# Reading the moving operand of every matmul, and writing its PSUM columns, in alternating runs of its two halves

## The diff under test

Each operand of `mm3` that has columns (the PSUM destination, the high and the low moving part) is given a three-dimensional access pattern: column `j*W/2 + i*run + e` is visited in the order i, j, e. For 512 columns that is 16 columns of the first half, 16 of the second, the next 16 of the first, and so on (32 runs); for 256 columns the runs have 4 columns (64 runs). Destination and moving operand are permuted alike, so each product lands where it did. The stationary operand, the number of matmuls and the bytes are as before.

```diff
         def _(pe):
+            def crossed(ap):
+
+                run = 16 if ap.shape[-1] == SEQ else 4
+                return ap.rearrange("p (j i e) -> p i j e", j=2, e=run)
+
             def mm3(dst, st, st_lo_part, mv_, mv_lo_part, start, stop, shared=False):
 
-                nc.tensor.matmul(dst, st, mv_, start=start, stop=False, skip_group_check=shared)
-                nc.tensor.matmul(dst, st, mv_lo_part, start=False, stop=False, skip_group_check=shared)
-                return nc.tensor.matmul(dst, st_lo_part, mv_, start=False, stop=stop, skip_group_check=shared)
+                to, hi, lo = crossed(dst), crossed(mv_), crossed(mv_lo_part)
+                nc.tensor.matmul(to, st, hi, start=start, stop=False, skip_group_check=shared)
+                nc.tensor.matmul(to, st, lo, start=False, stop=False, skip_group_check=shared)
+                return nc.tensor.matmul(to, st_lo_part, hi, start=False, stop=stop, skip_group_check=shared)
```

## The program it belongs to

```python
def hybrid_mixer(x, w_in, b_in, ...):
    z = x @ w_in + b_in
    z_pool, z_lru, z_b, z_c, z_h, z_gate = jnp.split(z, SPLIT_POINTS, axis=-1)
    y_pool = multiscale_pool(z_pool, pool_w, pool_scale)
    y_lru = rg_lru(z_lru, ...) @ lru_w_out
    y_conv = gated_short_conv(z_b, z_c, z_h, sconv_w, sconv_w_out)
    gates = jax.nn.sigmoid(z_gate).reshape(bsz, s, N_BRANCH, D_MODEL)
    merged = (gates[:, :, 0] * y_pool + gates[:, :, 1] * y_lru
              + gates[:, :, 2] * y_conv)
    return merged @ w_mix_out
...
def reference(x, mem, ...):
        mix = hybrid_mixer(x, ...)
        x = layer_norm(ALPHA * x + mix, ln_g[l, 0], ln_b[l, 0])
        xa = memory_cross_attention(x, mem, xa_w_q[l], xa_w_k[l], xa_w_v[l], xa_w_o[l])
        x = layer_norm(ALPHA * x + xa, ln_g[l, 1], ln_b[l, 1])
        ff = swiglu(x, ffn_w_gate[l], ffn_w_up[l], ffn_w_down[l])
        x = layer_norm(ALPHA * x + ff, ln_g[l, 2], ln_b[l, 2])
```

## Baseline

| what | value |
|---|---|
| time, median of 2 runs | 1010.5 us |
| span of the profiled execution | 1002.9 us |
| TensorE matmul (PE) busy | 985.7 us, 98% |
| TensorE weight load (PEld) busy | 904.5 us, 90% |
| VectorE (DVE) busy | 752.3 us, 75% |
| ScalarE (ACT) busy | 513.3 us, 51% |
| DMA, mean | 119 GB/s |
| granted TensorE clock, mean | 0.997 |

### Profiler output for the unedited kernel

How to read it: one execution, slowest core, us unless ns; L and a number is a source line. 1 busy time by engine, 2 the same in 40 slices (tenths; PEclk the granted TensorE clock), 3 DMA queues, 4 the chain that set the end, 5 groups by cost and what they waited for, 6 DMA issues and landing times.

```text
span 1002.9 us, 15939 instructions
## 1 busy us (share of the span) xinstructions
PE 985.7 (98%) x6604; PEld 904.5 (90%) x6604; DVE 752.3 (75%) x942; ACT 513.3 (51%) x721; POOL 17.2 (2%) x28
## 2 busy tenths in 40 slices
PE   8999999999999999999999999999999999999997
PEld 8988889898999998888899998899999999988995
DVE  5979798796999876364775554589988888796656
ACT  6673846657475673123554443366555554652432
POOL 1000000000000000000000000000000000000110
PEclk9999999999999999999999999999999999999999
DMA  8143433415334354235163331223434332252432
GB/s 310 50 131 122 143 110 121 132 43 189 105 110 124 106 161 134 83 106 210 43 210 126 126 118 51 85 80 106 133 104 127 102 110 84 103 192 85 110 80 84
DMA packets 96935, 119.07 MB, mean 119 GB/s; under 512 B 3404, under 2 KB 88032, under 8 KB 96864
## 3 DMA queue, kind: packets, MB, share of 16 engines
q1 hardware_dynamic: 92464, 106.97, 32.8%
q0 software_dynamic: 4256, 11.04, 3.8%
q10 hardware_dynamic: 144, 0.05, 0.0%
HBM read 111.23 MB, written 5.24 MB: 116 GB/s over the span
## 4 chain that ended last, share of the span: by engine, by line
PE 85%; DVE 6%; ACT 5%; issue 2%; DMA 1%; POOL 0%; DVEq 0%; ACTq 0%; POOLq 0%
PE ps L975 28%; PE ps L977 28%; PE ps L976 28%; PE ps L1004 1%; DVE wl L2233 1%; DVE wl L2434 1%; DMA xnat<-p 1%; ACT wh L1665 1%; ACT wh L1609 1%; DVE o L2421 1%; DVE v L2283 0%; DMA xnat<-q_sum 0%; PE ps L1292 0%; PE ps L1016 0%; ACT gates L1813 0%
## 5 line engine op out<-in xcount | busy, mean ns | idle before, releaser
L975 PE MATMUL ps<-xT_h,wh 128*128 128x256 f32 (+1 forms) x512 | 170.0, 332 | 2.1 <-DVE wl L2233 1.6
L976 PE MATMUL ps<-xT_l,wh 128*128 128x256 f32 (+1 forms) x512 | 169.2, 330 | 0.0
L977 PE MATMUL ps<-xT_h,wl 128*128 128x256 f32 (+1 forms) x512 | 169.1, 330 | 0.0
L2434 DVE TENSOR_TENSOR wl<-raw,wh 128x1024 fp32r<-128x1024 f32 x75 | 91.2, 1223 | 57.6 <-ACT wh L1665 57.4
L1665 ACT ACTIVATE wh<-raw 128x1024 fp32r<-128x1024 f32 x75 | 78.5, 1057 | 101.8 <-PE ps L977 67.4
L975 PEld LDWEIGHTS ps<-xT_h,wh 128*128 128x128 f32 x512 | 96.1, 188 | 12.0 <-issue 2.0
L976 PEld LDWEIGHTS ps<-xT_l,wh 128*128 128x128 f32 x512 | 96.6, 189 | 9.2
L977 PEld LDWEIGHTS ps<-xT_h,wl 128*128 128x128 f32 x512 | 96.2, 188 | 9.5
L975 PE MATMUL ps<-xa,wh 128*128 128x256 f32 x368 | 101.9, 277 | 0.4 <-DVE xa L2168 0.4
L976 PE MATMUL ps<-xa,wh 128*128 128x256 f32 x368 | 101.6, 276 | 0.0
L977 PE MATMUL ps<-xa,wl 128*128 128x256 f32 x368 | 101.6, 276 | 0.0
(11 more groups left out here) (347 smaller groups left out, 2620.9 us busy)
## 6 DMA issues: line engine op xcount, KB each, us to landing
raw<-in_w_in SPq DMA_DIRECT2D x42, 512.0 KB, 3.8
raw<-in_ffn_w_gate SPq DMA_DIRECT2D x20, 512.0 KB, 4.0
wx<-in_w_in SPq DMA_DIRECT2D x16, 512.0 KB, 4.8
raw<-in_ffn_w_down SPq DMA_DIRECT2D x7, 1024.0 KB, 5.1
gb<-in_ffn_w_up SPq DMA_DIRECT2D x10, 512.0 KB, 3.8
raw<-in_ffn_w_up SPq DMA_DIRECT2D x10, 512.0 KB, 4.5
raw<-in_lru_w_out SPq DMA_DIRECT2D x8, 512.0 KB, 3.4
raw<-in_sconv_w_out SPq DMA_DIRECT2D x8, 512.0 KB, 3.3
```

Of the source, the lines that this page charges most:

```text
L975: nc.tensor.matmul(dst, st, mv_, start=start, stop=False, skip_group_check=shared)
L976: nc.tensor.matmul(dst, st, mv_lo_part, start=False, stop=False, skip_group_check=shared)
L977: return nc.tensor.matmul(dst, st_lo_part, mv_, start=False, stop=stop, skip_group_check=shared)
L2434: nc.vector.tensor_tensor(w_slot(wl, phase, n).rearrange("p (k n) -> p k n", k=4), src, w_slot(wh, phase, n).rearrange("p (k n) -> p k n", ...
```

## Timing with the edit

New time over old: 1.0655, so slower.

The kernel became slower: 1074.52 us (median of 2 runs, 1074.47 to 1074.57) against 1010.5 us, a ratio of 1.0655 with a 95% interval of 1.0539 to 1.0771. The profiled execution has a span of 1072.7 us, 69.8 us more than before.

The account below looks back on a forecast made before the run. The prediction took TensorE to bound the kernel: 1010.5 us less 58 us from hiding the lost cycle gives 952 us, and 12 us allowed for VectorE waits gives 964 us, range 936 to 1045 us.

Parts of the forecast that it names:

- What bounds the kernel: Whole kernel: TensorE's matmuls, busy 985.7 of 1002.9 us, set the end, so the change acts wholly on that path.
- The reading of the distances: Two dense matmul stretches: 544 and 272.6 cycles for 512 and 256 columns, read as one lost cycle per 16 columns.
- the step from it: TensorE matmuls: if alternating halves hides the lost cycle, 58 us come back, which alone gives 952 us.
- the likely place of the loss: Matmul streaming: the order of addresses in the moving operand or in PSUM was held to lose the cycle.
- third way: Matmul streaming: the lost cycle belongs to something blind to addresses; time stays near 1010 us; within 2%: chance 0.22.
- The way to the other side: Matmul streaming: each jump between halves costs a cycle, adding 28 + 120 us, for 1158 us; slower by over 2%: 0.28.
- This term: About 4510 matmuls of 256 columns: 64 cycles (26.7 ns) more each if every jump costs one, 120 us added.
- the rival's own time: Whole kernel: 1158 us if each jump between the halves costs a cycle; slower by over 2% had chance 0.28.
- 12 us for waits on VectorE: TensorE faster by 6% pushes VectorE to about 92 of 100 us; late low weight parts cost an estimated 12 us.

## Review

### Why the prediction was wrong

**The main cause.** The change made the read of the moving operand slower, and TensorE, which sets the end, had nowhere to hide that. With the read alone in alternating runs the kernel took 1075.17 us, with the PSUM write alone 1005.11 us, beside 1007.57 us for the kernel before on the same chip; the whole change took 1074.52 us. The mean distance, from the start of one matmul to the start of the next, went from 227.5 to 240.4 ns for 512 columns and from 115.5 to 127.0 ns for 256, and in every group of matmuls that the trace tells apart by operands and width its median rose. The granted clock stayed at 1.00 in the windows that were read before and after, so the clock is not the cause.

**What bounds the kernel was right.** The prediction said that TensorE's streaming is the path that sets the end. PE was busy for 985.7 of 1002.9 us before and for 1061.6 of 1072.7 us after, and the summed distances between starts account for the whole growth of the span, 69.8 us: +45.5 us at 256-wide matmuls and +24.3 us at 512-wide ones, waits included, and nothing at the rest.

**The reading of the distances was right where it was made, the step from it failed.** The prediction read 544 and 272.6 cycles for 512 and 256 columns in two stretches as one lost cycle for every 16 columns, a cost of streaming. That fits the 512-wide matmuls (227.5 ns on average) and 3021 of the 4464 of 256 columns (113.3 ns); 1392 others start 117.8 ns apart in plain order, 283 cycles, so the rule does not cover the whole kernel. The prediction then held the order of addresses to be "the likely place of the loss" and took it that alternating halves could hide the lost cycle. This is the step that failed: it was to give back 58 us, and the span grew by 69.8 us. No row of the trace bore on that step: every matmul on the page read in plain order, so nothing there compared two orders. Five orders of reading were measured beside the plain one (runs of 16 and 4 columns, of 4 and 16, of 32, of 64, and the runs of 16 and 4 with the even ones first), and none brought a mean distance below it: the best, runs of 64 columns, left 512-wide matmuls at 227.5 ns. Where the lost cycle in 16 comes from stays open. The prediction's third way, that the lost cycle does not see addresses, is not refuted as to the lost cycle, which may have stayed with the price of short runs on top of it; its time of 1010 us did not come, because the read did see addresses. Nothing points at the order of the PSUM writes: writing in alternating runs left the distances at 227.5 and 115.7 ns and the kernel at 1005.11 us beside 1007.57 us. The Trainium skill, in "Advanced Engine Details and Errata", section "PSUM Cachelines", says that any non-contiguous pattern slows matmuls significantly, but also that every two consecutive elements should be contiguous. That run agrees with the second sentence and not with the first.

**The way to the other side was named, with the price wrong.** If alternating costs instead of hiding, the prediction charged one cycle for each jump between the halves, for 1158 us, and gave slower by over 2% a chance of 0.28. At 512 columns that is nearly what came: 32 runs cost 12.9 ns on average, 31 cycles, where 13.3 ns were charged. At 256 columns 64 runs cost about 31 cycles in the stretch that was read, not 64, and 11.5 ns on average over the kernel, not 26.7 ns. This term was to bring 120 us; the distances of the 256-wide matmuls grew by 45.5 us. The range ended at 1045 us, so the rival's own time lay far outside it, and the measured one too: a chance of 0.28 for slower stood beside a range that reached only 35 us past the old time.

**The price of a jump is not one number.** At 512 columns the mean distance was 250.7 ns with runs of 4 columns, 240.4 ns with 16, 237.1 ns with 32, and 227.5 ns with 64, as in plain order. At 256 columns runs of 4, 16, 32 and 64 gave 127.0, 120.3, 119.5 and 117.7 ns, against 115.5 ns in plain order. So shorter runs cost more, with the same number of bytes and dimensions. With runs of 64 the loss at 256 columns falls on the matmuls that were 113.3 ns apart in plain order (116.8 ns); those that were at 117.8 ns lose nothing (117.6 ns). Where the next run lies matters as well for the shortest: runs of 4 that went through the even runs first and the odd ones after took 118.8 ns instead of 127.0 ns, while runs of 16 in that order took 240.5 ns, as in the change. A fixed price for each run, or for the distance of the jump, explains neither the runs of 32 nor these two together. What happens at the end of a run, in the read alone or together with the weight load that overlaps it, was not settled.

The Trainium skill, in "Advanced Engine Details and Errata", section "SBUF Cachelines", says that SBUF, the memory that the moving operand is read from, is accessed in lines of 16 bytes and that two hits on a line are needed for full speed. Every run here holds at least 4 float32 columns, as many bytes as such a line, so by that rule the read would have kept its speed; the 240.4 ns of runs of 16 columns, as many bytes as four lines, disagree, and the measurement decides.

**The waits.** The prediction's 12 us for waits on VectorE belonged to a faster TensorE. With the slower one it went the other way: PE's busy time grew by 75.9 us, its waits fell from 10.5 to 4.3 us, and the span grew by 69.8 us.

### What to carry to other kernels

Where TensorE streams without gaps, read the moving operand in plain order: here runs of 16 float32 columns added 12.9 ns to the 227.5 ns of a 512-wide matmul, and of the orders tried only runs of 64 columns came out even, at that width. Permuting the PSUM destination in runs of 16 columns (512 wide) or 4 (256 wide) cost nothing that could be seen, so a layout that a later step wants is, at these run lengths, better made there than in the read. A cycle that is lost regularly shows that there is a limit, not which lever moves it: if all rows have one setting of that lever, the chance of harm deserves as wide a part of the range as the chance of gain.

### What the runs showed of the hardware that was not expected

- The write side of a matmul did not slow visibly with 32 runs of 16 columns in 512 or 64 runs of 4 in 256: 227.5 and 115.7 ns, against 227.5 and 115.5 ns in plain order.
- The loss is no simple count of jumps: at 512 columns 8 runs cost nothing, 16 runs cost 9.6 ns, 32 runs cost 12.9 ns and 128 runs cost 23.2 ns.
- Runs of 4 columns cost 11.5 ns in a 256-wide matmul when they swing between the halves, and 3.3 ns when they skip forward by one run.
- In plain order 256-wide matmuls of the same form come in two spacings, 3021 at 113.3 ns and 1392 at 117.8 ns. What sets them apart was not tested.
